# Rows of w1 and w3 taken in pairs by each partition, with the tokens modulated into the matching order

**Profiler page.** One profiled execution on the slowest core, in us unless ns is written; L12 is line 12 of the kernel. 1 busy time (PEld: TensorE's weight loads), 2 busy tenths in 40 slices (PEclk: granted clock), 3 DMA queues, 4 the chain that ended last, 5 costly groups with the idle time before them and its releaser, 6 DMA issues.

```text
span 888.1 us, 16932 instructions
## 1 busy us (share of the span) xinstructions
PE 817.5 (92%) x6982; PEld 514.7 (58%) x6982; DVE 405.9 (46%) x696; ACT 240.1 (27%) x449; POOL 83.5 (9%) x155
## 2 busy tenths in 40 slices
PE   5898999999989799999996999989899899999993
PEld 3588996587636355554542888558556355554541
DVE  0476898846622222323336643476821223233334
ACT  3742444633211111111103632452211111111112
POOL 4171000010110000000000254200000000000000
PEclk9999999999999999999998999999999899999996
DMA  9999895859999999989998996499999999999992
GB/s 356 368 267 320 270 377 180 292 189 379 393 343 397 392 396 392 392 320 397 394 397 312 329 241 193 148 384 390 338 382 396 392 397 392 392 373 396 395 398 80
DMA packets 142159, 300.60 MB, mean 338 GB/s; under 512 B 12576, under 2 KB 43584, under 8 KB 142072
## 3 DMA queue, kind: packets, MB, share of 16 engines
q1 hardware_dynamic: 135360, 286.53, 88.9%
q0 software_dynamic: 6384, 12.76, 5.0%
q10 hardware_dynamic: 328, 0.11, 0.1%
HBM read 291.77 MB, written 2.92 MB: 332 GB/s over the span
## 4 chain that ended last, share of the span: by engine, by line
PE 67%; DMA 14%; DVE 11%; ACT 3%; issue 3%; SPq 1%; DVEq 0%; ACTq 0%
PE ps L2116 21%; PE ps L2141 12%; DMA ring<-in_moe_w 8%; PE ps L2067 5%; PE ps L2207 3%; DMA ring<-in_w_mod 3%; PE ps L2037 2%; DMA ring<-in_na_w_in 2%; PE ps L2038 2%; PE ps L2233 2%; PE ps L2234 2%; PE ps L2235 2%; PE ps L1677 1%; DVE wlo L1123 1%; DVE pick L1451 1%
## 5 line engine op out<-in xcount | busy, mean ns | idle before, releaser
L2116 PE MATMUL ps<-ring,xg 128*64 128x256 f32 (+1 forms) x2432 | 253.2, 390 | 13.3 <-DMA ring<-in_moe_w 13.3
L2116 PEld LDWEIGHTS ps<-ring,xg 128*64 128x64 f32 (+1 forms) x2432 | 134.3, 129 | 103.3 <-issue 43.9
L1526 DVE SCALAR_TENSOR_TENSOR xres<-ps,gs,xres 128x512 f32<-128x512 f32 x128 | 90.0, 746 | 186.9 <-PE ps L2067 186.9
L2141 PE MATMUL ps<-ring,hidT 128*64 128x512 f32 (+1 forms) x608 | 120.9, 604 | 2.5 <-DMA ring<-in_moe_w 1.8
L1123 DVE TENSOR_TENSOR wlo<-ring,whi 128x1024 fp32r<-128x1024 f32 x56 | 66.8, 1220 | 17.7 <-ACT whi L813 17.6
L2141 PEld LDWEIGHTS ps<-ring,hidT 128*64 128x64 f32 (+1 forms) x608 | 33.3, 129 | 70.4 <-issue 57.2
L813 ACT CAST whi<-ring 128x1024 fp32r<-128x1024 f32 x56 | 56.8, 1046 | 51.6 <-DMA ring<-in_na_w_in 36.9
L1510 DVE TENSOR_TENSOR yg<-ps,g2keep 128x512 f32<-128x512 f32 x32 | 21.5, 689 | 75.4 <-PE ps L2141 75.4
L1677 PE MATMUL ps<-ring,pair 128*32 128x256 f32 x576 | 44.5, 419 | 12.3 <-DMA ring<-in_w_mod 7.2
L991 ACT COPY xg<-ps 128x384 f32<-128x384 f32 (+2 forms) x44 | 20.6, 469 | 120.4 <-PE ps L2038 114.7
L1004 ACT ACTIVATE silu<-ps 128x256 f32<-128x256 f32 x32 | 11.6, 382 | 131.8 <-PE ps L2116 131.8
(11 more groups left out here) (285 smaller groups left out, 1305.5 us busy)
## 6 DMA issues: line engine op xcount, KB each, us to landing
ring<-in_moe_w SPq DMA_DIRECT2D x384, 512.0 KB, 11.8
ring<-in_w_mod SPq DMA_DIRECT2D x96, 512.0 KB, 7.7
ring<-in_na_w_in SPq DMA_DIRECT2D x24, 512.0 KB, 9.4
ring<-in_cf_pw_w SPq DMA_DIRECT2D x24, 512.0 KB, 8.6
ring<-in_ab_w_out SPq DMA_DIRECT2D x8, 512.0 KB, 5.4
mods<-mod_scratch POOLq DMA_DIRECT2D x8, 512.0 KB, 7.3
urep<-uT SPq DMA_DIRECT2D x64, 35.5 KB, 3.5
urep<-uT POOLq DMA_DIRECT2D x64, 35.5 KB, 2.9
```

What stands on the lines that cost most here:

```text
L1526: V.scalar_tensor_tensor(out=dst, in0=ps[:, plan.spread_banks(m, i)[half], :], scalar=gs[:, t, place:place + 1], in1=dst, op0=ALU.mult, op ...
L2116: ins = T.matmul(ps[lo:lo + width, BW[a], c0:c0 + 2 * P], tile[:, k, o:o + width], raw[:, p.slot(u), w0:w0 + 2 * P], start=(q == 0 and kk ...
L2141: ins = T.matmul(ps[lo:lo + width, BY[a], :], hidT[:, a, o:o + width], raw[:, p.slot(u), half * HALF:(half + 1) * HALF], start=(q == 0), s ...
```

**Timings so far.**

| what | value |
|---|---|
| median of 3 runs | 895.89 us (892.01 to 898.37) |
| the profiled execution's own time | 889.9 us |
| its span in the profile | 888.1 us |
| TensorE busy | 817.5 us (92%) |
| VectorE busy | 405.9 us (46%) |
| ScalarE busy | 240.1 us (27%) |
| read from HBM | 291.77 MB, 332 GB/s over the span |
| expert weight units loaded, both layers | 384 of 512 KB, median 11.8 us from issue to landing |
| chain that ended last | PE 67%, DMA 14%, DVE 11%, ACT 3% |

**Computes.**

```python
def modulate(h, shift, scale):
    return h * (1 + scale) + shift

# moe_w1, moe_w3: (2, 16, 1024, 512); moe_w2: (2, 16, 512, 1024); h is (1, 256, 1024)
def moe_ffn(h, router_w, router_b, w1, w3, w2):
    t = h.reshape(-1, 1024)
    gates = route(t, router_w, router_b)          # two experts for each token, weights sum to 1
    out = jnp.zeros_like(t)
    for e in range(16):
        y = (jax.nn.silu(t @ w1[e]) * (t @ w3[e])) @ w2[e]
        out = out + gates[:, e:e + 1] * y
    return out.reshape(h.shape)

# in each layer, behind the mixer:
x = x + g2 * moe_ffn(modulate(rms_norm(x, norm2_g), sh2, sc2), router_w, router_b, w1, w3, w2)
```

**Change tried.** A unit of w1 or w3 had two pieces of 2 KB for each partition: row p of chunk 2q and row p of chunk 2q+1. Now partition p takes rows 8p+2q and 8p+2q+1, which lie next to each other in memory, as one piece of 4 KB; from one partition to the next these pieces are 16 KB apart. Chunk k of the weights therefore holds the rows 8p+k. To match, the tokens' columns are written in the order k, p: the modulation no longer works in place but reads `gain` (the tokens times the gain) and writes `htok`, the 8 elements of each group of columns going to places 128 elements apart. The buffers change places: `gain` and then `hthi` lie where `htok` was, `htok` and then `htlo` where `hthi` was. The router's transposes read `gain`, in natural order. The amount of data, the units, their order and the matmuls stay as they were.

```diff
-        htok = at("htok", [P, NT, D], 0)
+        gain = at("gain", [P, NT, D], 0)
+        htok = at("htok", [P, NT, D], 38)
...
-        hthi = at("hthi", [P, NT, D], 38, F32R)
-        htlo = at("htlo", [P, NT, D], 0, F32R)
+        hthi = at("hthi", [P, NT, D], 0, F32R)
+        htlo = at("htlo", [P, NT, D], 38, F32R)
...
                 else:
-                    src = src[0].rearrange("(k p) n -> p k n", p=P)[:, 2 * q:2 * q + 2, :]
-                    dst = dst.rearrange("p (k n) -> p k n", k=2)
+                    src = src[0].rearrange("(p k) n -> p (k n)", k=KC)[:, 2 * q * FF:(2 * q + 2) * FF]
                 eng.dma_start(dst, src).then_inc(p.landing(u), 16)
...
-                V.tensor_tensor(htok[:, t, :], xres[:, t, :], gain2, ALU.mult).then_inc(gained_set, 1)
+                V.tensor_tensor(gain[:, t, :], xres[:, t, :], gain2, ALU.mult).then_inc(gained_set, 1)
...
+            def modulated_by_step(t):
+
+                def natural(tile):
+                    return tile.rearrange("p (f k) -> p f k", k=KC)
+
+                V.scalar_tensor_tensor(out=htok[:, t, :].rearrange("p (k f) -> p f k", k=KC), in0=natural(gain[:, t, :]),
+                                       scalar=stat[:, 0, t:t + 1], in1=natural(mods[:, 3 * D:4 * D]),
+                                       op0=ALU.mult, op1=ALU.add).then_inc(h_set, 1)
...
-                modulated(htok, 0, mods[:, 3 * D:4 * D])
+                modulated_by_step(0)
...
-                modulated(htok, 1, mods[:, 3 * D:4 * D])
+                modulated_by_step(1)
...
                             ins = T.transpose(ps[:, 2 * t + a, k * P:(k + 1) * P],
-                                              htok[:, t, (4 * a + k) * P:(4 * a + k + 1) * P], ident)
+                                              gain[:, t, (4 * a + k) * P:(4 * a + k + 1) * P], ident)
```

**Outcome.** New time over old: 0.988, so faster.

The changed kernel took 884.03 us (median of 4 runs, 878.26 to 885.25) against 896.34 us (4 runs); the ratio is 0.988 with a 95% interval of 0.985 to 0.992. In a later series (10 runs against 13) it was 885.98 against 892.86 us, ratio 0.992 with 0.989 to 0.995. The two series give 12.3 and 6.9 us. The changed kernel's 14 runs have a median of 885.0 us and all 44 runs of the kernel before, in three series, one of 893.2 us, so the change is worth about 8 us. The profiled execution took 883.3 us and its span is 881.5 us.

A forecast was written before the change was run, and what follows sets the result against it. DMA and TensorE were taken as nearly balanced, so only some faster loads count: 11.4 us from loads plus 2 from the clock less 1.2 for the modulation, about 12 us, from 895.9 to 884 us; 8 times in 10 between 875 and 894.

The forecast's parts named there:

- The main cause: Expert loads of w1 and w3: 4 KB pieces raise the rate from 386 to 408 GB/s, 0.073 us less a unit.
- the 18.7 us of saved load time: Expert layers: what 256 units of w1 and w3 would save at 0.073 us each, were loads the limit throughout.
- the reason given: Near 786 us the ring is full and TensorE frees it; this slack ends most of what was gained before.
- The count of units: Expert layers: about 40 units up to 706 us and 38 behind 790 us count, 11.4 us over both layers.
- the one on the end of a layer: Loads behind 790 us, and the same in the first layer: 38 units count, saving 2.8 us a layer.
- The start of the layers: Loads up to 706 us, and the same in the first layer: about 40 units count, saving 2.9 us a layer.
- The modulation: Two strided calls a layer ahead of the first gather: 0.3 us more each, 1.2 us lost over both layers.
- The microsecond at the reduced clock in each layer: Near 700 us: a shorter TensorE wait saves perhaps 1 us a layer of time at the reduced clock.
- The way to the slower side: Loads of w1 and w3: reads 16 KB apart fall to some 370 GB/s, about 908 us; slower by over 1%: 0.08.

**Why the prediction was right, and which of its terms were off.**

- **The main cause, as predicted: the length of a piece sets the load rate, and the change makes it 4 KB.** While w1 and w3 came in 2 KB pieces the DMA engines moved 386 to 388 GB/s, in 4 KB pieces 406 to 410, the rate that w2 had before. A kernel with 2 KB pieces at the changed kernel's spread addresses was back at 386 GB/s and took 897.2 us, 1.004 times the kernel before; the changed kernel takes 0.988 to 0.992 times it. The single DMA packets say the same: one of 2 KB took 89.3 ns in the mean in the kernel before, two of them 178.5, and one of 4 KB (w2 and other weights) 170.7 ns there and 169.1 in the changed kernel. On longer pieces the Trainium skill, "DMA: Bandwidth & Descriptors", section "Why small descriptors are slow (HBM only)", names a fixed cost of about 3 cycles per packet beside 32-byte beats. An estimate from that page's figure is 64+3 cycles for 2 KB and 128+3 for 4 KB, so 2.3% more time in 2 KB pieces. The traces agree in direction and not in size: 409 against 386 GB/s is 6%, and the measurement decides.

- **That most of the 18.7 us of saved load time would not show was right, and the reason given was right.** Without a limit from TensorE 256 units at 0.073 us would have given 18.7 us; measured were 12.3 us in one series and 6.9 us in the other. TensorE sets the pace of the expert layers nearly everywhere. With the bytes of 112 units halved in the second layer, 72 us of load time less, the kernel took 879.7 us, only 4 to 6 us below the changed kernel. That layer's stretch from the first to the last product with w1 or w3 took 223.0 us against 230.0 with 4 KB pieces and 232.3 with 2 KB pieces. So some 9 us of that stretch hung on the loads with 2 KB pieces, all in its first 90 us, and 4 KB pieces got back about 2 of them. Much of the faster loading turned into idle DMA: in the second layer of the changed kernel the DMA engines are busy 0.61 of the time near 776 us (0.46 in a second profile) and wait for TensorE to free buffers, where the lowest share of four microseconds in that gap had been 0.89 in the kernel before. Such a gap is not the faster loading's alone, as one execution with short, spread pieces had 0.65 near 796 us.

- **The count of units was too high, and the term that failed is the one on the end of a layer.** The prediction took 40 units up to 706 us and 38 behind 790 us in each layer to count, 2.9 and 2.8 us, 11.4 us over both layers. By the means of the profiles the expert stretches and the ends behind them gained 4.3 + 1.4 in the first layer and 2.3 + 1.3 in the second, 9.3 us. The start of the layers gave what was forecast: 4.1 and 2.4 us up to the last 704 of a layer's 1216 products with w1 or w3, though the 2.4 are within the spread. Those 704 take 141.9 or 142.0 us with 2 KB pieces, with 4 KB and with halved loads alike (once 142.9), so among them the faster loads gave nothing, though the queue was backed up. Only the last products with w2 had waited. The load of 12.39 us from issue to landing, which had stood at 851.67 us in the chain, is gone from it, and the end behind the last product with w1 or w3 takes 25.9 us with whole and with halved loads (27.2 us with 2 KB pieces). A layer's end thus gave 1.3 or 1.4 us, half of its 2.8: counted from the start of the 704 products the loads ended some 2 us earlier, but TensorE was then the last to finish.

- **The modulation was mis-sized.** The prediction allowed 0.3 us more for a strided call; it is 0.73 us, 2.009 against 1.278 us. Four calls make 2.9 us rather than 1.2, of which the first in each layer is mostly hidden, as VectorE waited 0.79 us behind it. With the strided modulation and the old loads the kernel took 1.002 times as long as before (0.9998 to 1.0043), so some 2 us.

- **The microsecond at the reduced clock in each layer is not shown.** It was to come from a shorter wait of TensorE near 700 us. The wait did not clearly get shorter: TensorE was idle 4.2 us of the 22 from 688 us before, 5.0 after and 4.3 in a second profile of the changed kernel. The mean granted clock of these 22 us was 0.84 before and 1.00 after, but 0.84 again in that second profile. So whether the granted clock falls in such a wait varies from one execution to the next.

- **The way to the slower side did not come.** Reads 16 KB apart were to fall to some 370 GB/s; they run at 409. (The 256 units at 0.06 us more would have made some 911 us from 895.9, not the 908 named.) On large powers of two as a distance the Trainium skill, "DMA: Bandwidth & Descriptors", section "Latency and other measured facts", has copies between HBM tensors at 207 GB/s with a pitch of 512 KiB and at 103 with 4 MiB. No run here has such a pitch, and at 16 KB the traces show no loss.

That 884.03 us was measured where 884 was forecast is in part luck. The terms give 9.3 us from the loads, less 2 for the modulation and nothing for the clock, about 7 us, and all runs together about 8, where 12 were forecast. The 895.9 us from which the 12 were taken off was itself 2.7 us above the median of all 44 runs of the kernel before, so the two errors nearly cancelled.

**What to carry to other kernels.**

Where loads from HBM run full, compare the GB/s of stretches that differ in the length of a piece: 386 against 408 in one trace told what the longer piece would give to the rate. Then ask how much of it the other engine lets through: halving the bytes of a layer, as a probe, showed that only some 9 of its 232 us hung on loads at all. To find which ones, compare the time of the same products across kernels: the last 704 of a layer took 142 us whatever the loads. A reordering that makes the loads contiguous has to be paid for somewhere, here with 0.73 us for a strided call of 128 x 1024 elements on VectorE.

**What the runs showed of the hardware.**

- A scalar_tensor_tensor of 128 x 1024 float32 elements on VectorE took 1.278 us with neighbouring elements, 2.009 us when it wrote with a step of 512 bytes, 2.078 us when it read both inputs with a step of 32 bytes, and 1.990 us when it read and wrote with a step of 512 bytes. A stride on either side costs about the same, and both together no more. The Trainium skill, "SBUF — State Buffer", section "Door 1: The DMA port swizzle", speaks of 16-byte lines and a penalty for each access that goes to a new one; the runs agree, as steps of 32 and of 512 bytes cost alike. No run has a step below 16 bytes, so the size of the line is not tested.
- Over all expert units SyncE's issue of one took a median of 386 ns against 584 ns before. The median time from issue to landing rose from 11.8 to 14.9 us although each unit moves faster: 14.9 / 1.28 is between 11 and 12 units in the queue, where 11.8 / 1.33 was about 9. The deeper queue goes with the longer pieces: the median was 11.7 or 11.8 us in all four profiles with 2 KB pieces, the spread ones too, and 14.8 or 14.9 us in all three with 4 KB pieces throughout. Why was not tried.
- A DMA packet of 2 KB from HBM took 89.3 ns in the mean and one of 4 KB 170.7 ns in the same trace. An estimate from the two is a fixed part of 8 ns a packet (2 x 89.3 - 170.7).
